# Hybrid attention, convolution and PEER decoder layer: another order of the front part and of the first expert search

**Trace summary.** The page is one execution under the profiler, slowest core; times in us unless marked ns, Lnnn a source line. Parts: engine busy times, 40 slices in busy tenths (PEclk is TensorE's granted clock), DMA queues, the critical chain, the costliest instruction groups (busy, mean ns, idle before and its releaser), DMA issues.

```text
span 371.0 us, 3054 instructions; the slowest of 8 cores (365.8 to 371.0 us)
## 1 busy us (share of the span) xinstructions
PE 207.8 (56%) x1048; PEld 110.9 (30%) x1048; DVE 202.2 (55%) x408; ACT 81.8 (22%) x130; POOL 189.6 (51%) x168
## 2 busy tenths in 40 slices
PE   2898997349999787400765100964000005765985
PEld 2686575218876454300111000210000001111233
DVE  3399659939531299977800787903788674000011
ACT  3566577243262222301010001010000000000022
POOL 7178006522001027788545788668888787574000
PEclk9988799688899999855889555699555556999899
DMA  7999969713008999999999999999999999999500
GB/s 166 307 332 341 329 194 269 242 49 113 2 0 226 307 344 321 325 325 327 317 318 318 329 328 337 296 340 326 338 332 315 344 324 321 326 317 340 220 9 28
DMA packets 27775, 98.69 MB, mean 266 GB/s; under 512 B 3184, under 2 KB 4080, under 8 KB 27248
## 3 DMA queue, kind: packets, MB, share of 16 engines
q0 software_dynamic: 19008, 71.31, 58.9%
q1 hardware_dynamic: 8032, 25.10, 20.6%
q10 hardware_dynamic: 720, 2.10, 2.1%
HBM read 98.23 MB, written 0.26 MB: 265 GB/s over the span
## 4 chain that ended last, share of the span: by engine, by line
DMA 40%; PE 19%; POOL 16%; DVE 12%; ACT 6%; issue 6%; SPq 0%; POOLq 0%; DVEq 0%; ACTq 0%
DMA gbuf<-v_in,idx 22%; DMA gbuf<-u_in,idx 14%; POOL gbuf L445 13%; PE ps L1254 4%; POOL xacc L421 4%; DMA raw<-stream_in 3%; DVE wlo L672 2%; PE ps L1272 2%; PE ps L1148 2%; PE ps L974 2%; PE ps L976 2%; PE ps L975 2%; ACT whi L480 2%; ACT early L475 1%; PE ps L1202 1%
## 5 line engine op out<-in xcount | busy, mean ns | idle before, releaser
L1254 PE MATMUL ps<-gbuf,dg 128*64 128x512 f32 x256 | 75.6, 696 | 129.0 <-DMA gbuf<-v_in,idx 78.0
L925 DVE SCALAR_TENSOR_TENSOR junk<-gbuf,xn 128x1024 f32<-128x1024 f32 x64 | 78.4, 1225 | 56.8 <-DMA gbuf<-u_in,idx 54.0
L445 POOL DMA_INDIRECT gbuf<-u_in,idx x64 | 72.4, 1131 | 51.4 <-DVE idx L895 23.8
L445 POOL DMA_INDIRECT gbuf<-v_in,idx x64 | 75.6, 1181 | 28.7 <-issue 13.4
L1254 PEld LDWEIGHTS ps<-gbuf,dg 128*64 128x64 f32 x256 | 15.9, 150 | 188.0 <-issue 88.4
L430 POOL TENSOR_TENSOR products<-u,colc 128x992 f32<-128x992 f32 x6 | 15.8, 2640 | 33.8 <-ACT u L532 28.4
L637 ACT ACTIVATE gel<-dot 128x16 f32<-128x16 f32 x4 | 0.9, 216 | 128.5 <-DVE junk L925 128.5
L672 DVE TENSOR_TENSOR wlo<-raw,whi 128x1024 fp32r<-128x1024 f32 x15 | 20.5, 1389 | 11.2 <-ACT whi L480 11.1
L950 DVE TENSOR_TENSOR h<-ps,h 128x512 f32<-128x512 f32 x1 | 0.7, 691 | 46.7 <-PE ps L1254 46.7
L974 PE MATMUL ps<-whi,xhi 128*128 128x512 f32 x32 | 13.6, 425 | 4.8 <-DVE wlo L672 4.8
L421 POOL TENSOR_TENSOR xacc<-xacc,early 128x512 f32<-128x512 f32 x6 | 14.0, 2335 | 3.9 <-ACT early L475 3.5
(11 more groups left out here) (235 smaller groups left out, 343.3 us busy)
## 6 DMA issues: line engine op xcount, KB each, us to landing
raw<-stream_in SPq DMA_DIRECT2D x45, 512.0 KB, 15.5
gate_w<-gate_in POOLq DMA_DIRECT2D x4, 1024.0 KB, 11.9
xr<-xT_in ACTq DMA_DIRECT2D x3, 512.0 KB, 13.7
gbuf<-u_in,idx POOLq DMA_INDIRECT x64, 17.1
gbuf<-v_in,idx POOLq DMA_INDIRECT x64, 17.3
xr<-xT_in ACTq DMA_DIRECT2D x2, 256.0 KB, 4.5
raw<-stream_in SPq DMA_DIRECT2D x2, 256.0 KB, 6.8
xo<-x_own SPq DMA_DIRECT2D x1, 384.0 KB, 17.2
```

The lines of the kernel that those rows point to most:

```text
L445: pool.indirect_dma_start(gbuf[:, m % GBUF], None, expert_u if rows == "u" else expert_v, bass.IndirectOffsetOnAxis(ap=idx[:, j, i:i + 1], ...
L925: dve.scalar_tensor_tensor(junk[:], gbuf[:, m % GBUF], 1.0, xn2[:], ALU.mult, ALU.mult, accum_out=dot[:, j, i:i + 1]).then_inc(dot_done, 1)
L1254: last = pe.matmul(ps[own_half(i), PEER], dg[:, j % 2, n], gbuf[:, m % GBUF, i * S:(i + 1) * S], start=((j, n) == (0, 0)), stop=((j, n) == ...
```

**Starting point.**

| | before |
|---|---|
| time, median of 3 (lowest to highest) | 374.9 us (374.22 to 377.9) |
| the profiled execution: its time, and the span on its slowest core | 372.81 us, 371.0 us |
| PE / DVE / ACT / POOL busy, share of the span | 56% / 55% / 22% / 51% |
| chain that ended last: DMA / PE / POOL / DVE / ACT | 40% / 19% / 16% / 12% / 6% |
| in that chain: gathers of v and u in flight, GpSimd issuing them | 22%, 14%, 13% |
| in that chain: squares of x added on GpSimd | 4% |
| DMA moved | 98.69 MB, of it 71.31 MB by the queue of the gathers |

**Reference program.**

```python
xn = rmsnorm(x, ln_mix);  z = xn @ w_in      # q | k | v (512 each) | 8 forget logits | GLU value | GLU gate (512 each)
q, k = rmsnorm per head of 64;  F = cumsum(log_sigmoid(z_f + b_f))
logits = q @ k.T / 8 + F[t] - F[s], causal;  y_attn = softmax(logits) @ v
y_conv = silu(layernorm(causal_conv31(glu_value * sigmoid(glu_gate))))
h = x + concat(rmsnorm(y_attn), rmsnorm(y_conv)) @ w_out
# PEER, for each token and each of 8 heads, on xn2 = rmsnorm(h):
s1, s2 = q1 @ sub_keys1.T, q2 @ sub_keys2.T  # 128 scores each
v1, i1 = top_k(s1, 16);  v2, i2 = top_k(s2, 16)
vs, ic = top_k(v1[:, None] + v2[None, :], 16)          # 256 sums
idx = i1[ic // 16] * 128 + i2[ic % 16]                 # 16 of 16384 experts
h = h + sum(softmax(vs) * gelu(expert_u[idx] . xn2) * expert_v[idx])
h = h + sigmoid(rmsnorm(h, ln_pl) @ w_pl_gate) * (p @ w_pl_proj)
```

**Patch.** It acts at two places. In the front part:

- the sums of squares of x for all tokens are taken in three additions of 1024 columns on VectorE, where GpSimd had seven of 512;
- the tiles of the queries are loaded between the two halves of the GLU tiles;
- TensorE's order is K, sums, queries, GLU (first half), forget gate, transposes of K, of the forget gate and of the queries, GLU (second half), log forget sums, `rows_to_features(1)`, logits, V; the orders on ScalarE and VectorE follow it. The normalisation of the queries comes before the second GLU half, and the V splits go around the forget-gate sum (`negf`); `rows_to_features(1)` comes ahead of the logits.

In the first of the four PEER steps:

- the first expert is that of the largest key of either half, and its index is written at once; the next seven come from the 8 x 8 sums of the eight largest of each half; only then are the second eight keys of each half found, and experts 8 to 15 from the 256 sums;
- the index is written as uint32 by the instruction that forms it, with no copy after it (in all four steps);
- six dot products of step 0 come ahead of the search of step 1.

```diff
@@ -347,20 +348,25 @@
                 load(K0 + i)
             sp.dma_start(wf[:], w_f).then_inc(wf_in, 16)
             sp.dma_start(xo[:], x_own).then_inc(xo_in, 16)
-            for i in range(2 * CC):
+            for i in range(CC):
                 load(GLU0 + i)
             for i in range(CC):
                 load(Q0 + i)
+            for i in range(CC, 2 * CC):
+                load(GLU0 + i)
             for i in range(CC):
                 sp.wait_ge(wlo_done, split_count(i))
                 load(V0 + i)
             sp.dma_start(keys[:], keysT).then_inc(late_in, 16)
...
@@ -414,13 +420,6 @@
             assert n[0] == N_CONSTS, n[0]
 
 
-            for m in range(1, KC):
-                pool.wait_ge(xsq_done, m // 2 + 1)
-                if m >= 2:
-                    pool.wait_ge(xsq_used, m - 1)
-                pool.tensor_tensor(xacc[:], xsq[:, 0] if m == 1 else xacc[:], xsq[:, m % 2], ALU.add).then_inc(xsq_used, 1)
-
-
...
@@ -436,10 +435,10 @@
             for step_no, (rows, j) in enumerate(GATHERS):
                 for i in range(TOP):
                     m = step_no * TOP + i
-                    if i == 0:
-                        pool.wait_ge(idx_done, 1 if step_no == 0 else j + 2)
-                    elif step_no == 0 and i == TOP // 2:
-                        pool.wait_ge(idx_done, 2)
+                    if step_no == 0 and i in (0, 1, TOP // 2):
+                        pool.wait_ge(idx_done, (0, 1, TOP // 2).index(i) + 1)
+                    elif i == 0:
+                        pool.wait_ge(idx_done, j + 3)
                     if m >= GBUF:
                         gather_free(pool, m)
...
@@ -470,9 +469,9 @@
                                scale=colc[:, C_LNMIX + k:C_LNMIX + k + 1]).then_inc(xhi_done, 1)
 
             def squares(i):
-                if i >= 1:
-                    act.wait_ge(xsq_used, 2 * i - 1)
-                act.activation(xsq, xr[:, 2 * i:2 * i + 2], ACT.Square).then_inc(xsq_done, 1)
+                if i >= 2:
+                    act.wait_ge(xsq_used, i - 1)
+                act.activation(xsq if i else xacc[:], xr[:, 2 * i:2 * i + 2], ACT.Square).then_inc(xsq_done, 1)
 
             def split_hi(n):
...
@@ -510,55 +509,53 @@
                 if t >= 2:
                     act.wait_ge(ksum_done, t - 1)
                 act.activation(ksq[:, t % 2], ps[:, KBANK[t]], ACT.Square, scale=rb[:, t]).then_inc(ksq_done, 1)
+
+            act.wait_ge(q_mm, 1)
+            act.activation(qs[:].rearrange("p h d -> p (h d)"), ps[:, QUERY, 0:256], ACT.Copy, scale=rq).then_inc(qs_done, 1)
+            act.wait_ge(qs_done, 1)
+            act.activation(qsq[:], qs[:], ACT.Square).then_inc(qsq_done, 1)
             act.wait_ge(ksum_done, TT)
             root("key", krr[:], ksum[:], scale=1.0 / DH)
+            act.wait_ge(qrr_done, 1)
+            root("query", qrr[:], qrr[:], scale=1.0 / DH)
+
...
             act.wait_ge(f_mm, 1)
             act.activation(fT, ps[0:2 * H, FBANK], ACT.Copy).then_inc(fT_done, 1)
+            for j in range(CC):
+                act.wait_ge(kT_mm, j + 1)
+                act.activation(kT[:, j], ps[:, LBANK[j]], ACT.Copy).then_inc(kT_done, 1)
+            glu_out(0)
...
                            scale=qgain[:, 1:2]).then_inc(qT_done, 1)
+            gate_sigmoid(1)
+            split_hi(3 * CC)
+            split_hi(3 * CC + 1)
+            act.wait_ge(negf_done, 2)
+            act.activation(bias[OWN:P], negf[OWN:P], ACT.Copy).then_inc(neg_hi, 1)
             glu_out(1)
...
@@ -676,10 +673,16 @@
                 x_lo(c)
                 dve.wait_ge(whi_done, c + 1)
                 dve.tensor_tensor(wlo[:, 0, part], raw[:, slot(K0), part], whi[:, 0, part], ALU.subtract).then_inc(wlo_done, 1)
+            def squares_added(i):
+                dve.wait_ge(xsq_done, i + 1)
+                dve.tensor_tensor(xacc[:], xacc[:], xsq, ALU.add).then_inc(xsq_used, 1)
+
             for i in range(1, CC):
                 x_lo(2 * i)
                 x_lo(2 * i + 1)
                 split_lo(i)
+                if i >= 2:
...
@@ -704,6 +708,8 @@
                 dve.wait_ge(ksq_done, t + 1)
                 dve.tensor_reduce(ksum[:, t], ksq[:, t % 2].rearrange("p (h d) -> p h d", h=H), AX.X,
                                   ALU.add).then_inc(ksum_done, 1)
+            dve.wait_ge(qsq_done, 1)
+            dve.tensor_reduce(qrr[:], qsq[:], AX.X, ALU.add).then_inc(qrr_done, 1)
             inverse_root("key", krr[:]).then_inc(krr_done, 1)
             dve.wait_ge(krr_done, 1)
...
+
+            inverse_root("query", qrr[:]).then_inc(qrr_done, 1)
+            dve.wait_ge(qrr_done, 2)
+            dve.tensor_tensor(qs[:], qs[:], qrr[:].unsqueeze(2).broadcast_to([P, CC, DH]), ALU.mult).then_inc(qn_done, 1)
+            split_lo(2 * CC)
...
+            split_lo(2 * CC + 2)
+            split_lo(2 * CC + 3)
 
 
...
+            conv_sums(0, 1)
             dve.wait_ge(f_raw, 5)
...
+            conv_sums(1, 2)
+            gated(1)
             dve.wait_ge(nls_mm, 1)
             dve.tensor_copy(negf[OWN:P], ps[OWN:P, FBANK]).then_inc(negf_done, 1)
             dve.wait_ge(negf_done, 1)
             dve.tensor_tensor_scan(negf[OWN:P], negf[OWN:P], negf[OWN:P], 0.0, ALU.add,
                                    ALU.bypass).then_inc(negf_done, 1)
...
+            split_lo(3 * CC)
+            split_lo(3 * CC + 1)
             dve.wait_ge(neg_hi, 1)
             dve.tensor_tensor(bias[96:P], negf[96:P], bias[96:P], ALU.subtract).then_inc(neg_lo, 1)
-            conv_sums(0, 2)
-            gated(1)
-            split_lo(3 * CC)
-            inverse_root("query", qrr[:]).then_inc(qrr_done, 1)
...
             split_lo(3 * CC + 2)
             split_lo(3 * CC + 3)
+            conv_sums(2, 3)
             conv_sums(3, 5)
...
+            one, two = slice(0, 8), slice(8, TOP)
+
+            def find(at, top, src):
+
+                return [step(dve.max_index(a, t, v)) for a, t, v in zip(at, top, src)][-1]
+
+            def second_eight(top, at, src, rest):
                 k = [step(dve.match_replace(r, t[:, one], v, NEG)) for t, v, r in zip(top, src, rest)]
-                if not early:
-                    places(one, src)
                 need(k[-1])
...
+            def experts(j, slots, keys_each):
+
                 n_slots = slots.stop - slots.start
-                shape = [P, 2, n_slots, TOP]
-                step(dve.tensor_scalar(ab[:, 0, slots], ic[:, slots], 4, None, ALU.logical_shift_right))
-                need(step(dve.tensor_scalar(ab[:, 1, slots], ic[:, slots], 15, None, ALU.bitwise_and)))
+                bits = keys_each.bit_length() - 1
+                shape = [P, 2, n_slots, keys_each]
+                places = eq[:, :, slots, 0:keys_each]
+                step(dve.tensor_scalar(ab[:, 0, slots], ic[:, slots], bits, None, ALU.logical_shift_right))
+                need(step(dve.tensor_scalar(ab[:, 1, slots], ic[:, slots], keys_each - 1, None, ALU.bitwise_and)))
                 need(step(dve.tensor_copy(abf[:, :, slots], ab[:, :, slots])))
                 for r in range(2):
-                    k = step(dve.tensor_tensor(eq[:, r, slots], abf[:, r, slots].unsqueeze(2).broadcast_to([P, n_slots, TOP]),
-                                               iota16[:].unsqueeze(1).broadcast_to([P, n_slots, TOP]), ALU.is_equal))
+                    k = step(dve.tensor_tensor(places[:, r], abf[:, r, slots].unsqueeze(2).broadcast_to([P, n_slots, keys_each]),
+                                               iota16[:, 0:keys_each].unsqueeze(1).broadcast_to([P, n_slots, keys_each]),
+                                               ALU.is_equal))
                 need(k)
...
+                need(step(dve.tensor_tensor(places, places, i16f[:, :, 0:keys_each].unsqueeze(2).broadcast_to(shape), ALU.mult)))
+                need(step(dve.tensor_reduce(e12[:, :, slots], places, AX.X, ALU.add)))
+                dve.scalar_tensor_tensor(idx[:, j, slots], e12[:, 0, slots], float(NK), e12[:, 1, slots], ALU.mult,
+                                         ALU.add).then_inc(idx_done, 1)
+
+            def sums(n, dst):
+                return step(dve.tensor_tensor(dst, v16[:, 0, 0:n].unsqueeze(2).broadcast_to([P, n, n]),
+                                              v16[:, 1, 0:n].unsqueeze(1).broadcast_to([P, n, n]), ALU.add))
+
+            def largest(j):
                 dve.wait_ge(rtok_done, 1)
                 dve.tensor_scalar(nvm[:, j:j + 1], vs[:, j, 0:1], rtok[:], -1.0, ALU.mult, ALU.mult).then_inc(nvm_done, 1)
+
+            def first_routing():
+
+                halves = [key_scores(0, r) for r in range(2)]
+                top, at = [v16[:, r] for r in range(2)], [i16[:, r] for r in range(2)]
+                for r in range(2):
+                    dve.wait_ge(sc_mm, r + 1)
+                    need(step(dve.max(top[r][:, one], halves[r])))
+                    k = find([at[r][:, one]], [top[r][:, one]], [halves[r]])
+                need(k)
```

(157 more changed lines are left out.)

87 lines of the change are left out of this document (20 added, 67 removed).

**Predicted.** The front part was taken as bound by waits between engines in TensorE's fixed order, the gather stage by a full DMA stream; 374.9 - 10.4 + 1 gave near 365.5 us, range 361 to 370 us.

**After the run.** New time over old: 0.973, so faster.

The kernel takes 365.6 us (median of 4 runs, 363.2 to 366.56) where the kernel before takes 374.9 us: the ratio is 0.973, with a 95% interval from 0.966 to 0.980. The profiled execution took 365.22 us, with a span of 363.2 us on its slowest core.

The account below looks back on a forecast made before the run.

Parts of the forecast that it names:

- Three waits of 14.9 us: Front part before V: TensorE waits 1.8 us for squares, 8.2 us for normalised queries, 4.9 us for last V split; all removed.
- 4.5 us of it come back: Front part: forget gate moves behind first GLU half, logits wait for its scan and bias; V starts some 10.4 us earlier.
- The squares count 1.8 us: Front part: TensorE's 1.8 us wait for squares added by GpSimd goes, as VectorE should have them before K ends.
- From V to the search nothing changes: From V to the first search: TensorE's work stays the same and everything moves with V's earlier start.
- The earlier search gives 0 to 1 us: First search: gathers start 4 to 5 us earlier within their stage, credited 0 to 1 us because they share a full stream.
- The way to a slower kernel: Gather stage: six dots delay the second search, DMA idles later; near 380 us if front part gives only 3 us.
- the ring: Gather stage: the 12 gather buffers; 6 to 11 would come free late, leaving DMA idle in later steps.
- The added 1 us for contention and small waits: Whole kernel: 1 us added to the forecast sum for contention and small waits.

**Why the prediction was right.**

The main cause of the faster kernel is the new front part, which takes waits out of TensorE's program ahead of V: from 28 us on they add up to 15.7 us before and 7.1 us after, in the median of the cores. With the front part alone the ratio was 0.970 (0.963 to 0.978), with the whole change 0.973 (0.966 to 0.980), and with the search and the early dots alone 0.998 (0.994 to 1.0015). Behind the front part a full DMA stream carries the gain to the end. The prediction was 365.5 us in a range of 361 to 370 us, and the kernel took 365.6 us. The way there was right in the main, but that the two times meet so closely is luck: in this pair of traces two terms of the sum were off and cancelled.

- **Three waits of 14.9 us leave TensorE's path** (1.8 us for the squares, 8.2 us for the queries, 4.9 us for the last V split). This held: none of the three is in the trace after. The last two had the same size on all cores. The first did not: in the kernel before it was 0 to 4.0 us, and on another chip, with the search changed and the front part as before, 0.5 to 4.6 us with a median of 3.8 us.
- **4.5 us of it come back, since the logits now wait for the forget gate, so V starts 10.4 us earlier.** The mechanism was right and the size was off. What came back is 7.1 us of waits: 6.1 us ahead of the logits, 0.8 us for the copy of the gate's logits, which ScalarE does behind four splits, and 0.2 us for the log forget values (core 1; the 6.1 us are the same on all cores). V starts 8.2 us earlier in the median of the cores, and 8.4 us on core 7, from which the waits of before were read. Another chip has 85.3 us with the old front part and 74.5 us with the new one, 10.8 us, where the wait for the squares was longer; so 10.4 us was not far off, though not for the reason given. Part of the 6.1 us is VectorE's order. With the subtraction that ends the bias put ahead of two V splits, the wait was 4.4 us, and V came 2.2 us sooner after the scan. Another part is that the scan of the forget gate took 2.96 us where it had taken 2.40 us. A product of the convolution ran beside it on GpSimd in both kernels, 3.2 us long before and 2.2 us after; what made the scan longer is not shown.
- **The squares count 1.8 us.** On core 7 the sums started 2.6 us earlier, but they are 16 small matmuls that take 2.3 us in all, in place of 8 that took 1.2 us. The result of the square root behind them came 0.5 to 3.1 us earlier on the cores 0, 3, 5 and 7. With the three wide additions moved back to GpSimd, TensorE still did not wait for them and the ratio was 0.962 (0.953 to 0.971). The term belongs to the wide additions and not to VectorE, as the prediction had it.
- **From V to the search nothing changes.** This was missed. From the first V matmul to `h1` it is 36.3 us instead of 38.0 us, by the medians of the moments, and so the 8.2 us are 9.9 us at `h1`. On core 7 TensorE had a granted clock of 0.83 and 0.88 in the first two stretches of 10 us of V, and after the change 0.97 and 1.00. The share at the lower of its two levels, 1.2 GHz, fell. There the stretch to `h1` took 35.6 us; on core 1, with 0.96 and 0.81, it took 37.2 us. The other chip shows the same 1.6 us between the old and the new front part (36.9 and 35.3 us). This gain of the clock stood in no term, and it is about what the second point had too much. Why the clock was higher was not tried.
- **The earlier search gives 0 to 1 us, as the DMA stream is already full.** This held within what can be measured. The first gather came 5.3 us sooner after `h1`, and the stretch from `h1` to the last expert is 232.9 us instead of 233.5 us (medians of the cores' own differences); on another chip it was 1.6 us shorter with the new search than without. With the search and the early dots alone the kernel took 372.4 us against 373.6 us. That the stream is full shows in the run with 4.19 MB of weights loaded a second time: the stretch grew by 13.5 us, which is 310 GB/s, near the 319 to 327 GB/s of the stage. The Trainium skill (HBM Reference, Specifications) gives about 358 GB/s for a core when both cores of a pair stream; the stage runs at about nine tenths of that by the trace.
- **The way to a slower kernel: six dots ahead of the second search let the ring run dry.** Half of it happened. GpSimd stood still for 5.6 to 9.0 us ahead of a gather on each core. But the ring did not run dry: in that hole on core 4 the DMA's busy share is 1.00, at 351 GB/s. With all dots behind the second search again the ratio was 0.969 (0.963 to 0.975), the same within the intervals; GpSimd then waited 2.3 to 7.5 us six gathers earlier.

The added 1 us for contention and small waits has no counterpart of its own. The spans of the slowest core shrank by 7.8 us (371.0 to 363.2 us) in the two profiled executions, the medians of the times by 9.3 us, and the last expert in the median of the cores by 11.0 us; cores of one kernel differ by up to 9 us, so a sum made on one core is not surer than that.

**What to carry to other kernels.**

Ask of every stage whether its DMA stream is full before you shorten the work that issues into it. Here 5.3 us off the path to the first gather gave between nothing and 2 us, a hole of 8 us in the issuing cost nothing that could be measured, and 8 to 10 us off the stage ahead of the stream came through whole. In a program with several engines in fixed order, add up the waits that a new order removes, and then follow the operation that was moved back all the way to its consumer, through each engine's queue: what comes back is as long as that chain, and work put just ahead of its last link (two V splits here, 1.7 us) adds to it. Read such moments over all cores, since one core may differ from the next by more than the effect.

**What the runs showed of the hardware.**

- One addition of 128x1024 fp32 took 2.41 to 3.44 us on GpSimd and 1.23 us on VectorE. Before the change, on core 7, GpSimd's last addition of half that width took 5.81 us, from 31.5 us on, while VectorE ran four splits in a row from 32.7 to 38.4 us; the shortest took 1.29 us.
- The forget gate's scan over 64x512 and a product of 128x992 on GpSimd, side by side, took 2.40 and 3.2 us before the change and 2.96 and 2.2 us after it; the shortest product took 2.1 us.
- The third group of query transposes (those of the third PEER step) came 19.1 to 21.9 us after `h1` on the eight cores before, and 19.1 to 35.3 us after it with the whole change, where four cores were late. On one of them, core 1, TensorE waited 1.6 us for the DMA of a query tile and then 9.5 us for something that the profile does not name. With the front part alone three other cores were late, by up to 16 us. The time of the kernel does not show it. What makes a core late was not tried.
